# A block with gated convolution and DeltaNet on eight cores: another order of head, inverse, maps and scan

### What does this kernel compute?

```python
n = rms_norm(h, g_mix)
b_a, c_a, x_a, qkv, z, beta_f, beta_b, alpha_f, alpha_b, gate_a, gate_dn = split(n @ w_in)
y_a = c_a * dwconv_centred(b_a * x_a, conv_a)
q, k, v = split(silu(dwconv_centred(qkv, conv_qkv)))
q, k = l2_norm(q) * 128 ** -0.5, l2_norm(k)
o = gated_delta_rule(q, k, v, g_f, beta_f) + flip(gated_delta_rule(flip(q), ..., flip(beta_b)))
y_dn = rms_norm(o, g_dn_norm) * silu(z)
h = h + (sigmoid(gate_a) * (y_a @ w_a_out) + sigmoid(gate_dn) * (y_dn @ w_dn_out)) @ w_o
h = h + square(relu(rms_norm(h, g_ffn) @ w_ff1)) @ w_ff2
h = h + sigmoid(rms_norm(h, g_ple) @ w_ple_gate) * (p @ w_ple_proj)
out = rms_norm(h, g_final)
```

### Which lines change?

It reorders the list. Squares go between the input parts; the sums go ahead of the last units of tiles 0 and 1, and ScalarE's and VectorE's half of `norm` becomes a step of its own (`roots`), with `split(2)` ahead of the spread. Six of the eight `small` units go between the units of tile 2, and `gates_in` behind them. Every tile's `split(i + 1)` now stands behind the second unit. Tiles 5 and 6 stand whole ahead of the first `grow`, and the convolutions and token turns of tiles 4 to 7 are placed by hand between the units of tile 7 and the first inverse steps; `key_lengths` and `scan_columns` stand among them. Two units stand behind each map and `own_q`, one behind the other products, the links, the bases and the scan's steps (before: one behind each map and link, two behind each scan step). The first base goes into the other pair of banks and waits for two step maps, the next base for the third. `evac` steps now follow the last unit of their job directly.

By these orders the planner puts the last third of the slabs into other slots. The loads' order is the same. Of the diff, left out are the places where a bank's number is written as `scan_banks(n)` and where `roots` enters a table of parts.

```diff
@@ -114,6 +114,11 @@
     return (0, 0) if n == 0 else divmod(n + 1, 2)
+def scan_banks(n):
+    return 2 * ((n + 1) % 2)
 def unit_matmuls(j, k):
     if len(JOBS[j]) == 1:
@@ -167,15 +172,13 @@
 def project(i):
     units = [("kv", i, k) for k in range(KD)]
-    ahead = [("split", i + 1)] if 0 < i < KV_TILES - 1 and i != H + 1 else []
-    early = [("tokens", i - 2)] if i >= H + 2 else []
-    late = [("tokens", i - 1)] if 2 < i <= H else []
-    return [*units[:2], *ahead, *units[2:5], *early, *units[5:7], *late, *units[7:], ("kv_norm", i), ("kv_conv", i)]
-START_FILL, INVERSE_FILL, MAPS_FILL, SCAN_FILL = 14, (2, 1), 1, 2
+    late = [("tokens", i - 1)] if i > 2 else []
+    return [*units[:2], ("split", i + 1), *units[2:7], *late, *units[7:], ("kv_norm", i), ("kv_conv", i)]
+INVERSE_FILL, MAPS_FILL, LINKS_FILL, SCAN_FILL = (2, 1), 2, 1, 1
 OWN_MAPS = NB
 MAPS_AT = {0: 0, OWN_MAPS: 1, 1: 2, 2: 3, 3: 4}
@@ -183,27 +186,27 @@
 def make_schedule():
     s = [("two_parts", 0), ("square", 0), ("first_split", 0, 0), ("first_split", 1, 0), ("two_parts", 1),
-         ("first_split", 0, 1), ("first_split", 1, 1), ("two_parts", 2), ("two_parts", 3), *(("square", j) for j in range(1, 4))]
-    for k in range(0, KD, 2):
+         ("first_split", 0, 1), ("first_split", 1, 1), ("square", 1), ("two_parts", 2), ("square", 2),
+         ("two_parts", 3), ("square", 3)]
+    for k in range(0, KD - 2, 2):
         s += [("kv", i, k + n) for i in range(2) for n in range(2)]
-        if k == KD - 2:
-            s[-2:-2] = [("sums",)]
-    s += [("small", 0), ("small", 1), ("norm",), ("split", 2), *(("small", k) for k in range(2, KD)),
-          ("kv_norm", 0), ("gates_in",), ("kv_norm", 1), ("kv_conv", 0), ("kv_conv", 1), ("own_norm",)]
-    beside = {3: {1: [("make_ident32",)], 3: [("tokens", 0)], 5: [("tokens", 1)], 7: [("spread", 0), ("spread", 1), ("gate_sums",)]},
+    s += [("sums",), ("roots",), ("kv", 0, KD - 2), ("kv", 0, KD - 1), ("split", 2), ("kv", 1, KD - 2), ("kv", 1, KD - 1),
+          ("norm",), ("kv_norm", 0), ("small", 0), ("small", 1), ("kv_norm", 1), ("kv_conv", 0), ("kv_conv", 1), ("own_norm",)]
+    beside = {2: {k: [("small", k + 2)] for k in range(KD - 2)},
+              3: {1: [("make_ident32",)], 3: [("tokens", 0)], 5: [("tokens", 1)], 7: [("spread", 0), ("spread", 1), ("gate_sums",)]},
               4: {1: [("decay", 0), ("decay", 1)]}}
     for i in range(2, H):
         steps = project(i)
         if i == 2:
-            steps.append(("log_decays",))
+            steps[-2:] = [("gates_in",), *steps[-2:], ("log_decays",)]
         for st in steps:
             s.append(st)
             if st[:2] == ("kv", i):
                 s += beside.get(i, {}).get(st[2], [])
     dense = []
-    for i in range(H, KV_TILES):
+    for i in (H,):
         steps = project(i)
         for st in steps:
             dense.append(st)
@@ -212,7 +215,10 @@
     steps = dense_steps(range(job_at("wd")))
     steps.insert(1, ("tokens", KV_TILES - 2))
     steps.insert(3, ("tokens", KV_TILES - 1))
-    dense += [("halo_make",), *steps]
+    last = [("kv", H + 3, k) for k in range(KD)]
+    dense += [*last[:2], ("key_lengths",), last[2], ("kv_norm", H + 2), ("tokens", H), last[3], ("kv_conv", H + 1),
+              *last[4:6], ("tokens", H + 1), last[6], ("kv_conv", H + 2), last[7], ("kv_norm", H + 3), ("kv_conv", H + 3),
+              ("halo_make",), *steps]
     is_unit = lambda st: st[0] in ("kv", "unit", "halo")
@@ -221,6 +227,8 @@
             st = dense.pop(0)
             s.append(st)
             units -= is_unit(st)
+        while dense and dense[0][0] == "evac":
+            s.append(dense.pop(0))
     def upto(st):
         while st in dense:
@@ -231,8 +239,8 @@
     upto(("kv", H, KD - 1))
     s += [("key_factors",), ("key_roots",), ("make_k", 0), ("make_k", 1)]
     upto(("kv_norm", H))
-    s += [("split", H + 2), ("seed",), ("level", 1), ("first_inverse",), ("key_lengths",)]
-    fill(START_FILL)
+    s += [("split", H + 2), ("seed",), ("level", 1), ("first_inverse",), *(("kv", H + 1, k) for k in range(KD)),
+          ("kv_norm", H + 1), *(("kv", H + 2, k) for k in range(KD)), ("split", H + 3)]
     for l in range(1, GROW):
         for what in ("grow", "join"):
             for g in range(GROUPS):
@@ -252,7 +260,7 @@
     for step in (("maps", 0), ("maps", OWN_MAPS), ("maps", 1), ("own_qk",), ("rows",), ("maps", 2), ("own_q",),
                  ("maps", 3), ("links", 1), ("links", 2), ("links", 3), ("base", 0)):
         s.append(step)
-        fill(MAPS_FILL)
+        fill(MAPS_FILL if step[0] in ("maps", "own_q") else LINKS_FILL)
     for n in range(1, CH - 1):
         if n % 2:
             s.append(("base", n))
@@ -869,13 +877,15 @@
             def step_bank(n, h):
-                return extra[:, 2 * (n % 2) + h // 2, (h % 2) * P:(h % 2 + 1) * P]
+                return extra[:, scan_banks(n) + h // 2, (h % 2) * P:(h % 2 + 1) * P]
             def base(n):
                 if n == 0:
-                    pe.wait_ge(smap_s, NB - 1)
+                    pe.wait_ge(smap_s, NB - 2)
                 else:
+                    if n == 1:
+                        pe.wait_ge(smap_s, NB - 1)
                     pe.wait_ge(sta_s, n)
                     pe.wait_ge(std_s, n)
                 for h in range(H):
...
@@ -1101,10 +1111,12 @@
                     wait_slab(act, 0)
                 A(by_depth(kv_hi, i)[:, depths(h)], kv_weights(i)[:, depths(h)], ACT.Copy).then_inc(fhi_s, 1)
-            def norm():
+            def roots():
                 act.wait_ge(var_s, 1)
                 A(rs[0:CW, 0, CH:2 * CH], rs[0:CW, 0, 0:CH], ACT.Sqrt)
                 A(tiny[:, 1, 0:NB], tiny[:, 0, 0:NB], ACT.Sqrt).then_inc(root_s, 1)
+            def norm():
                 act.wait_ge(rstd_s, 1)
                 A(in_banks(rs[:, 0, :]), extra[:, 2:4, 0:XC // 2], ACT.Copy).then_inc(spread_s, 1)
...
@@ -1384,7 +1396,6 @@
                 V.tensor_tensor(rs[0:CW, 1, :].rearrange("p (c n) -> p c n", n=CW), over(by_chunk[3], CW),
                                 ident[0:CW, 0:CW].unsqueeze(1).broadcast_to([CW, CH, CW]), ALU.mult).then_inc(diag_s, 1)
                 link(rsqrt_steps(*by_block))
-                dve.wait_ge(spread_s, 1)
             def own_norm():
                 for k in range(KD):
@@ -1393,6 +1404,8 @@
                 last.then_inc(nown_s, 1)
             def kv_norm(i):
+                if i == 0:
+                    dve.wait_ge(spread_s, 1)
                 dve.wait_ge(kv_s, i + 1)
                 V.tensor_tensor(in_banks(kv_normed(i)), kv_psum(i), in_banks(rs[:, 0, :]), ALU.mult).then_inc(kvn_s, 1)
...
@@ -1825,6 +1838,7 @@
             def halo_make():
                 pool.wait_ge(kv_s, KV_TILES)
+                pool.wait_ge(conv_s, KV_TILES - 1)
                 pool.wait_ge(nown_s, 1)
                 pool.wait_ge(masks_in_s, 16)
                 link(G.memset(halo_t, 0.0))
```

More of the change, by code:

```diff
@@ L926, in o @@
                 def o(h):
-                    return extra[OWN, 2 + h // 2, (h % 2) * P:(h % 2 + 1) * P]
+                    return extra[OWN, scan_banks(CH - 1) + h // 2, (h % 2) * P:(h % 2 + 1) * P]
                 for h in range(H):
@@ L1208, in state_made @@
                     act.wait_ge(kept_s, n - 1)
-                A(states[n % 2][:, 0:2, :], extra[:, 2 * (n % 2), 0:2 * P].rearrange("p (h n) -> p h n", h=2), ACT.Copy)\
+                A(states[n % 2][:, 0:2, :], extra[:, scan_banks(n), 0:2 * P].rearrange("p (h n) -> p h n", h=2), ACT.Copy)\
                     .then_inc(sta_s, 1)
@@ L1221, in o_norm @@
                         act.wait_ge(oc_s, 1)
-                    A(o_junk[OWN, h, :], extra[OWN, 2 + h // 2, (h % 2) * P:(h % 2 + 1) * P], ACT.Square,
+                    A(o_junk[OWN, h, :], extra[OWN, scan_banks(CH - 1) + h // 2, (h % 2) * P:(h % 2 + 1) * P], ACT.Square,
                       accum_out=o_t[OWN, 0, h:h + 1]).then_inc(osq_s, 1)
@@ L1319, in final @@
                 A(row_t[:, 1:2], row_t[:, 0:1], ACT.Sqrt).then_inc(froot_s, 1)
-            parts = {"two_parts": two_parts, "square": square, "first_split": first_split, "norm": norm, "split": split,
-                     "kv_conv": kv_conv, "tokens": tokens, "gates_in": gates_in,
+            parts = {"two_parts": two_parts, "square": square, "first_split": first_split, "roots": roots, "norm": norm,
+                     "split": split, "kv_conv": kv_conv, "tokens": tokens, "gates_in": gates_in,
                      "gate_sums": gate_sums, "key_roots": key_roots, "decay": decay, "join": join, "first_inverse": first_inverse,
@@ L1602, in state_made @@
                 dve.wait_ge(step_s, n + 1)
-                V.tensor_copy(states[n % 2][:, 2:4, :], extra[:, 2 * (n % 2) + 1, 0:2 * P]
+                V.tensor_copy(states[n % 2][:, 2:4, :], extra[:, scan_banks(n) + 1, 0:2 * P]
                               .rearrange("p (h n) -> p h n", h=2)).then_inc(std_s, 1)
@@ L1653, in o_norm @@
                         dve.wait_ge(osq_s, 2)
```

(4 more changed lines are left out.)

### Where does the old version spend its time?

How to read it: one execution, slowest core, us unless ns; L and a number is a source line. 1 busy time by engine, 2 the same in 40 slices (tenths; PEclk the granted TensorE clock), 3 DMA queues, 4 the chain that set the end, 5 groups by cost and what they waited for, 6 DMA issues and landing times.

```text
span 321.5 us, 5789 instructions; the slowest of 8 cores (312.8 to 321.5 us)
## 1 busy us (share of the span) xinstructions
PE 278.5 (87%) x2482; PEld 176.7 (55%) x2482; DVE 123.5 (38%) x273; ACT 103.3 (32%) x227; POOL 9.0 (3%) x19
## 2 busy tenths in 40 slices
PE   0699979995899999999799899999799999775763
PEld 0698979795899755555466455644333333221222
DVE  2582579599654551533224634122210000000232
ACT  4660648954322314370521113330311110000141
POOL 0000003000000100000050000000000000000000
PEclk9996599999559999999999999999999999899996
DMA  7999112030020299996642599999999999999910
GB/s 148 353 336 339 48 25 108 0 133 2 22 110 0 84 322 322 330 372 281 262 159 104 190 326 332 354 334 339 340 348 340 351 347 333 315 347 338 388 41 33
DMA packets 11402, 74.41 MB, mean 231 GB/s; under 512 B 1264, under 2 KB 1904, under 8 KB 2928
## 3 DMA queue, kind: packets, MB, share of 16 engines
q1 hardware_dynamic: 11376, 74.03, 67.2%
HBM read 73.77 MB, written 0.26 MB: 230 GB/s over the span
## 4 chain that ended last, share of the span: by engine, by line
PE 53%; DMA 21%; DVE 13%; ACT 8%; issue 3%; SPq 1%; DVEq 0%; ACTq 0%
PE dense L995 22%; DMA ring_b<-stream 17%; PE extra L792 7%; DMA xn<-x_in 4%; PE extra L850 2%; PE extra L737 2%; PE extra L894 2%; PE dense L724 2%; PE dense L1011 2%; PE extra L824 1%; DVE conv_t L1402 1%; DVE conv_t L1403 1%; PE extra L884 1%; PE dense L725 1%; PE dense L726 1%
## 5 line engine op out<-in xcount | busy, mean ns | idle before, releaser
L724 PE MATMUL dense<-n_hi,kv_hi 128*128 128x264 f32 x128 | 42.6, 333 | 12.4 <-DVE kv_lo L1371 10.6
L725 PE MATMUL dense<-n_lo,kv_hi 128*128 128x264 f32 x128 | 39.9, 312 | 0.0
L726 PE MATMUL dense<-n_hi,kv_lo 128*128 128x264 f32 x128 | 39.8, 311 | 0.0
L724 PEld LDWEIGHTS dense<-n_hi,kv_hi 128*128 128x128 f32 x128 | 27.8, 217 | 13.5 <-DVE kv_lo L1371 10.6
L725 PEld LDWEIGHTS dense<-n_lo,kv_hi 128*128 128x128 f32 x128 | 27.8, 217 | 0.2 <-issue 0.2
L726 PEld LDWEIGHTS dense<-n_hi,kv_lo 128*128 128x128 f32 x128 | 27.8, 217 | 0.0
L995 PE MATMUL dense<-ring_a,k_t 128*64 128x512 f32 x72 | 25.3, 596 | 2.0 <-issue 2.0
L995 PE MATMUL dense<-ring_b,k_t 128*64 128x512 f32 x88 | 25.4, 596 | 1.3 <-issue 1.2
L995 PE MATMUL dense<-ring_a,n_own 128*64 128x512 f32 x80 | 24.3, 610 | 0.0
L995 PE MATMUL dense<-ring_a,k_tok 128*64 128x512 f32 x48 | 18.2, 598 | 5.3 <-DMA ring_a<-stream 5.3
L995 PE MATMUL dense<-ring_b,n_own 128*64 128x512 f32 x64 | 21.0, 610 | 1.7 <-ACT conv_t L1267 1.7
(11 more groups left out here) (293 smaller groups left out, 453.2 us busy)
## 6 DMA issues: line engine op xcount, KB each, us to landing
ring_b<-stream SPq DMA_DIRECT2D x29, 1024.0 KB, 13.8
ring_a<-stream SPq DMA_DIRECT2D x28, 1024.0 KB, 17.1
ring_c<-stream SPq DMA_DIRECT2D x6, 1024.0 KB, 15.6
a_wide<-stream SPq DMA_DIRECT2D x3, 1024.0 KB, 19.6
xn<-x_in SPq DMA_DIRECT2D x4, 528.0 KB, 10.9
ring_a<-stream SPq DMA_DIRECT2D x2, 512.0 KB, 9.2
masks<-masks_in SPq DMA_DIRECT2D x1, 800.0 KB, 14.2
h_t<-x_own SPq DMA_DIRECT2D x1, 256.0 KB, 14.3
```

Of the source, the lines that this page charges most:

```text
L724: mm(o, kv_hi[:, i % 2, w], n_hi[:, k, t], start=first_k, stop=False)
L725: mm(o, kv_hi[:, i % 2, w], n_lo[:, k, t], start=False, stop=False)
L726: last = mm(o, kv_lo[:, i % 2, w], n_hi[:, k, t], start=False, stop=last_k)
```

### What were the times without the change?

| | |
|---|---|
| median of 3 runs | 327.19 us (326.16 to 337.65) |
| the profiled execution | 323.26 us, span of its slowest core (core 0) 321.5 us |
| span of the eight cores | 312.8 to 321.5 us |
| TensorE busy (core 0) | 278.5 us, 87% of the span |
| VectorE, ScalarE, GpSimd busy | 123.5, 103.3, 9.0 us |
| moved by DMA | 74.41 MB, mean 231 GB/s |

### What did the forecast say?

The weight stream (DMA 0.99 busy, 204 to 298 us) was taken as the bound; 4.9 (emptied queue) + 5.4 (L) = 10.3 us off the profiled 323.26 gave 313.0, plus 3.9 for the median 316.9; range 310 to 323.

### What happened to the run time?

Run time went down by 2.9%.

The changed kernel takes 318.35 us (median of 4 runs, 315.54 to 331.35), the kernel before 326.93 beside it: the ratio is 0.9711 with a 95% interval of 0.9626 to 0.9796, so it is faster. Executions in which some cores ran at a lower clock and took several per cent longer (here that of 331.35 us, which the median still counts) are left out of the ratios and of the times by which the experiments are read, and such cores are left out where a profile is read. The profiled execution took 319.72 us.

A forecast was written before the change was run, and what follows sets the result against it.

The forecast's parts named there:

- Head, 3.2 us: Start of the kernel: tile 2 starts at 30.1 instead of 33.63, its product near 39.0 instead of 42.16, 3.2 us gained.
- The table switch, costed at nothing: ScalarE in the head: moving gates_in adds a 1.28 us table switch, hidden beside two VectorE steps of 0.75 us.
- Tiles 5 to 7: Keys, values, inverse: tiles 5 and 6 end at 72.2, tile 7 at 87.6, with new turn waits of 2.0 and 3.1 us.
- First map 134.2: End of the inverse: TensorE's list of 38.3 us sets the time; the map starts at 134.2, not 138.34.
- Maps and scan, 56.3 us: First map to own output: 56.3 us in place of 58.1, with waits of 2.0 ("wa") and 1.1 (third step map).
- L: How much earlier "wd" comes: 5.9 us by the lists, taken as 5.4; own output at 190.5 instead of 196.45.
- The queue empty before "wd": Load queue runs empty before "wd" ends, so the 41st load lands 4.8 us after issue; end moves 4.9 us plus L.
- Rival (4): Load queue not empty before "wd": each slab left takes 3.08 us off the 4.9, two give 323.1; chance 0.09.
- The main case: The summed forecast holds: time 313 to 320 us; chance 0.61.
- Rival (3): Core 0's early clock sag: it gets back two thirds of its 8.4 us besides, time 311.3; chance 0.12.
- Rival (2): Clock falls behind the new waits of 2.0 and 3.1 us; 32 us more at 1.2 GHz undoes the gain; chance 0.06.
- Rival (1): Maps and scan eat the lead, L near 0, time 321 to 322; chance 0.12.

### Why was the prediction right, and where not?

The time (316.9 forecast, 318.35 measured) and the class came out. The mechanism held in its direction: loads leave earlier, the stream sets the end, and a core at nearly full clock gains. But most terms of the sum came out smaller than forecast, 6.1 us in place of 10.3, and the clock moved both ways beside them.

- **Head, 3.2 us: missed.** The start of tile 2 was right (30.1 forecast, 30.18). But tile 2's product came at 40.93, not 39.0:

```profile
40.93 0.71 DVE L1410 TENSOR_TENSOR sq_x<-dense,rs 128x528 f32<-128x528 f32 x1 [0.98 <-PE dense L734]
```

  I priced six small units at the 2.98 us that they take in a row; between tile units, one of each takes 1.50 us together (31.64 to 33.14), not 0.72 + 0.50, and six times 0.28 us make 1.7 of the 1.9 us missed. The lead over the 42.16 of the earlier trace rows is 1.2 us, about what the old head in two kernels then showed. Most of the lead at tile 2's start was the small products' own time, moved behind it; the 1.2 us that are left are no more than the clock that the old head loses near 34 us.
- **The table switch, costed at nothing: right.**

```profile
36.85 1.28 ACT L1151 ACT_TABLE_LOAD   x1
38.14 0.21 ACT L1151 ACTIVATE tiny<-cols 128x8 f32<-128x8 f32 x1
...
42.41 1.28 ACT L1134 ACT_TABLE_LOAD   x1
44.00 0.63 ACT L1134 ACTIVATE k_t<-conv_t 128x512 f32<-128x512 f32 x1 [0.31 <-DVE conv_t L1416]
```

  The switch ends at 43.69, and the Silu waits for VectorE's convolution till 44.00. The Trainium skill (ScalarE: Activation LUTs, What ACT_TABLE_LOAD costs) adds a drain of 1.38 us to it; the load at 36.85 shows none: the next activation starts at 38.14, 0.01 us behind its end, and the load itself 0.02 us behind the activation ahead of it (35.79 for 1.04 us).
- **Tiles 5 to 7: the head's miss handed on.** `grow` at 74.10 (72.2 forecast), tile 7's end at 91.34 (87.6). The wait for tile 5's turn was 1.52 (2.0), for tile 7's 2.12 (3.1): both where they were forecast, both shorter. The stretch from `grow` to tile 7's end is 1.8 us longer than forecast all the same. Half clock behind the first of these waits took 1.7 (a mean of 0.96 in the four microseconds from 84 and, shown here, of 0.61 in the next four); the wait itself is 0.5 shorter, and 0.6 is not placed:

```profile
88.00:92.00 4.00, 4.00 (x41) 3.86 (x39) 3.02 (x5) 1.87 (x4) 0.17 (x1) 0.61 0.02 4
```

- **First map 134.2: 136.36.** The 46.6 us from tile 7 to here came to 45.0. Of the 2.0 us gained here some 1.8 are the clock: core 5 before lost 3.5 us to it (16 x 0.11, twice), core 6 the 1.7 just named. Core 5 before:

```profile
24.00:40.00 16.00, 15.20 (x222) 14.52 (x221) 8.81 (x25) 7.56 (x14) 0.00 (x0) 0.89 0.62 217
72.00:88.00 16.00, 11.44 (x158) 10.59 (x158) 11.43 (x20) 7.46 (x11) 0.00 (x0) 0.89 0.19 68
```

- **Maps and scan, 56.3 us: 56.6 at full clock.** The wait at "wa" was forecast as 2.0 and is 3.08; the one at the third step map, 1.1, is 0.15. The forecast did not see that `b_sb` stands behind the OWN map.
- **L, 5.4 us: 3.9.** Own output leads by 3.4 instead of 5.9: 2.2 us of that were missing at the first map already.
- **The queue empty before "wd", 4.9 us: 2.2.** This term carried most of the miss, 2.7 of 4.2 us. The 41st load landed at 211.5. An empty queue would have given 209.0 - 3.9 + 4.8 = 209.9; the 40th was still landing till 208.3. The 1.6 us from 209.9 to 211.5, and 1.1 more behind them (81.2 us to the last slab instead of 80.1), make the 2.7. So a core at nearly full clock gained 10.3 - 1.5 - 2.7 = 6.1 us by these terms, 6.0 by the spans. Rival (4) was partly true. That the stream sets the end was right.
- **The clock.** The main case left core 0's loss as it was. Rival (3) happened in the head and inverse, on every core and not on the slowest alone: from 72 to 88 us, behind the wait of the earlier trace rows, the mean clock was 0.68 to 0.89 on all eight cores and is 0.98 or more now. The slowest core came to its first map 8.0 us sooner (147.21 to 139.23), those at full clock 2. Rival (2) happened too: at the turns, where I put it, on five of eight cores, and behind the wait at "wa", where I did not look for it. There it took 6.3 us back on the slowest cores, 0.46 for each of 13.7 us at half clock, where the forecast took 0.32. The Trainium skill (TensorE: Matmul & The Clock Gate, HAM oscillation) names waits between bursts as the cause of such a fall; the filled and the removed wait at "wa" agree with it (half clock on none of 42 cores, on 26 of 36 with the wait). Rival (1), L near 0, failed on cores at full clock, but held on core 5, whose turn came at 204.91 (203.66 before).

That the median came out within 1.5 us of the forecast is luck in good part. Between the two profiled executions the slowest core gained 3.6 us only: 8.0 at its first map, of which it lost 5.7 by own output (57.3 us before, 63.0 now), and 1.3 behind it. The medians lie 8.6 us apart because the profiled execution stood 3.7 below its median before and stands 1.4 above it now; what the other executions gained, and where, no trace shows. The order of tiles 5 to 7 was not run by itself, either: with it and the old head the ring opens at 92.4 to 93.0 us on cores 1, 2 and 5 instead of 98.80, and the first map comes at 137.4 to 138.0, so that it is worth the earlier loads above all.

### What carries over to other kernels?

When consumers are pulled forward, follow their producer through every in-order queue: here a copy stood behind another that waited for a map two steps on, and moving the matmul alone changed nothing. A wait of three microseconds in a dense stretch of TensorE is to be priced with the clock behind it, not by its length: here up to 6.3 us besides, on the cores that set the time, and shorter waits cost clock too (1.5 us at the turn of tile 5, 1.73 at "wa"). And a lead is measured where the same work lies behind it, not at the start of a stretch into which work has been moved.

### What was not expected of the hardware?

The same wait did not do the same to all cores: 3.05 to 3.16 us at "wa" left 10 of 36 cores at full clock, 11 with one short stretch at 1.2 GHz and 15 with a long one, while 1.73 us gave only short ones (5 of 8 cores). Filling it with products kept the clock on all eight cores and cost those at full clock 1.1 us (57.8 for 56.6), since the products ran 1.3 us longer than the wait; removing it brought them 2.5 us (own output 190.5 for 193.0) and kept the clock as well. And the head's gain of 1.2 us was no more than the clock: from 30 to 44 us the old head had means of 0.50 to 0.88 on all 24 cores that ran it, the new one 0.99 or 1.00.
